# Which queue issues the value pages of the sample sequences in a two-layer decoder step

**Trace summary.** How to read it: one execution, slowest core, us unless ns; L and a number is a source line. 1 busy time by engine, 2 the same in 40 slices (tenths; PEclk the granted TensorE clock), 3 DMA queues, 4 the chain that set the end, 5 groups by cost and what they waited for, 6 DMA issues and landing times.

```text
span 3120.3 us, 57845 instructions
## 1 busy us (share of the span) xinstructions
PE 2733.1 (88%) x21296; PEld 2531.2 (81%) x21296; DVE 1232.2 (39%) x2098; ACT 772.8 (25%) x1076; POOL 159.5 (5%) x299
## 2 busy tenths in 40 slices
PE   5999897987879579999979997979797796799997
PEld 4999796975656569999969996969676566699997
DVE  3333124365633543332153331244646345533312
ACT  2333023220012233322233320232201122333221
POOL 0000001001330000000000000010113200000000
PEclk8999798975555689999969997989655557899998
DMA  6222623212453112222342226233124531122231
GB/s 201 87 87 87 184 87 93 77 41 59 115 168 102 41 53 87 86 87 73 89 142 87 87 87 185 87 89 79 50 59 120 162 92 48 50 86 87 72 92 67
DMA packets 524671, 291.40 MB, mean 93 GB/s; under 512 B 20545, under 2 KB 518882, under 8 KB 524162
## 3 DMA queue, kind: packets, MB, share of 16 engines
q1 hardware_dynamic: 513154, 266.58, 29.3%
q0 software_dynamic: 11392, 23.23, 2.6%
HBM read 285.98 MB, written 3.77 MB: 93 GB/s over the span
## 4 chain that ended last, share of the span: by engine, by line
PE 81%; DVE 6%; issue 4%; DMA 3%; SPq 3%; ACT 2%; DVEq 0%; ACTq 0%; POOL 0%; POOLq 0%
PE ps L610 61%; PE ps L731 5%; PE ps L729 3%; DMA sb_wslot<-w_ada 3%; PE ps L621 2%; PE ps L778 2%; PE ps L805 2%; PE ps L630 1%; PE ps L593 1%; PE ps L788 1%; SPq L458 1%; DVE sb_x L1202 1%; ACT sb_h L907 1%; SPq L456 1%; PE ps L751 1%
## 5 line engine op out<-in xcount | busy, mean ns | idle before, releaser
L610 PE MATMUL ps<-sb_h_lo,sb_w_hi 128*128 128x272 f32 x3360 | 697.2, 289 | 0.0
L917 ACT ACTIVATE sb_w_hi<-sb_wslot 128x1024 fp32r<-128x1024 f32 (+2 forms) x322 | 333.0, 1037 | 1444.8 <-PE ps L610 1310.9
L1153 DVE TENSOR_TENSOR sb_w_lo_ffn<-sb_wslot,sb_w_hi 128x1024 fp32r<-128x1024 f32 (+1 forms) x272 | 324.3, 1195 | 776.5 <-ACT sb_w_hi L917 776.0
L610 PE MATMUL ps<-sb_h_hi,sb_w_hi 128*128 128x272 f32 x2816 | 585.7, 289 | 31.2 <-DVE sb_h_lo L1180 31.2
L610 PE MATMUL ps<-sb_h_hi,sb_w_lo_ffn 128*128 128x272 f32 x2816 | 585.3, 289 | 0.0
L610 PEld LDWEIGHTS ps<-sb_h_lo,sb_w_hi 128*128 128x128 f32 x3360 | 531.8, 190 | 0.0
L610 PEld LDWEIGHTS ps<-sb_h_hi,sb_w_hi 128*128 128x128 f32 x2816 | 445.7, 189 | 32.3 <-issue 32.3
L610 PEld LDWEIGHTS ps<-sb_h_hi,sb_w_lo_ffn 128*128 128x128 f32 x2816 | 442.3, 190 | 0.0
L610 PE MATMUL ps<-sb_act_hi,sb_w_hi 128*128 128x272 f32 x1408 | 294.2, 290 | 11.1 <-DVE sb_w_lo_ffn L1153 11.1
L610 PE MATMUL ps<-sb_act_lo,sb_w_hi 128*128 128x272 f32 x1408 | 293.1, 289 | 0.0
L610 PE MATMUL ps<-sb_act_hi,sb_w_lo_ffn 128*128 128x272 f32 x1408 | 292.8, 289 | 0.0
(11 more groups left out here) (245 smaller groups left out, 3046.7 us busy)
## 6 DMA issues: line engine op xcount, KB each, us to landing
sb_wslot<-ffn_w_gu SPq DMA_DIRECT2D x176, 512.0 KB, 3.7
sb_wslot<-w_ada SPq DMA_DIRECT2D x144, 512.0 KB, 5.1
sb_wslot<-ffn_w_down SPq DMA_DIRECT2D x64, 512.0 KB, 3.8
sb_wslot<-w_in SPq DMA_DIRECT2D x32, 512.0 KB, 3.8
sb_wslot<-ffn_w_down SPq DMA_DIRECT2D x32, 384.0 KB, 3.3
sb_down<-key_pages POOLq DMA_DIRECT2D x128, 96.0 KB, 2.2
sb_down<-key_pages SPq DMA_DIRECT2D x128, 96.0 KB, 2.0
sb_wslot<-w_out SPq DMA_DIRECT2D x16, 512.0 KB, 4.0
```

Of the source, the lines that this page charges most:

```text
L610: last = mm(ps[:, 2 * pair + b, 0:TH], weights, moving[:, kc, b * TH:(b + 1) * TH], start=first, stop=final)
L917: act_fn(w_hi[s][:, 0:rows, 0:cols], wslot[i][:, 0:rows, 0:cols], ACT.Copy).then_inc(w_hi_done.sem, 1)
L1153: v.tensor_tensor(w_lo[s][:, 0:rows, 0:cols], wslot[i][:, 0:rows, 0:cols], w_hi[s][:, 0:rows, 0:cols].bitcast(F32), ALU.subtract).then_inc ...
```

**Timings so far.**

| what | value |
|---|---|
| median of three runs | 3120.13 us (3118.73 to 3126.48) |
| profiled execution, time | 3122.29 us |
| profiled execution, span | 3120.3 us |
| TensorE busy | 2733.1 us, 88% of the span |
| VectorE, ScalarE, GpSimd busy | 39%, 25%, 5% |
| chain that ended last | PE 81%, DVE 6%, issue 4%, DMA 3%, SPq 3%, ACT 2% |
| moved by DMA | 291.40 MB, mean 93 GB/s |

**Task.**

```python
mod = (c @ w_ada_l + b_ada_l).reshape(c.shape[0], N_MOD, -1)      # 1024 x 9216 weights
sh1, sc1, gt1, sh2, sc2, gt2, sh3, sc3, gt3 = [mod[:, m][:, None, :] for m in range(N_MOD)]
x = x + 0.5 * gt1 * rms_norm(swiglu(rms_norm(x, g[0]) * (1 + sc1) + sh1, w_gu[0], w_dn[0]), g[1])
xl, gl, q, k, v, qi, ki, wi = project(rms_norm(x, g[2]) * (1 + sc2) + sh2, w_in_l, pos)
# prompt: for each of 4 blocks of 128 queries, 8 heads over the top 256 keys
idx, valid = select_keys(qi, wi, ki, pos, n_sel)
# samples: 16 pages of 128 past keys and values each, found by page_table
phys = page_table[jnp.arange(DB)[:, None, None], pidx // page]
ks = jnp.where(in_past, cache_k[layer, phys, off], k_new)
vs = jnp.where(in_past, cache_v[layer, phys, off], v_new)
y_att = sparse_attend(q, ks, vs, valid)                           # softmax(q k) v
x = x + gt2 * rms_norm(concat(y_lru, y_att) @ w_o, g[3])
x = x + 0.5 * gt3 * rms_norm(swiglu(rms_norm(x, g[4]) * (1 + sc3) + sh3, w_gu[1], w_dn[1]), g[5])
```

**Modification.** The sync queue no longer issues value pages, and no longer waits for the key products; in that place it issues the remaining three groups of eight `w_ada` tiles in one go. GpSimd's queue issues the pages of all eight sequences, one sequence after the other, and waits for the key products ahead of sequence 5. Destinations, sizes and the work of the other engines are unchanged.

```diff
-        V_POOL = 5
+        IN_ARENA = 5
@@ sync queue
                 pieces(ADA2, ada, first=5 * DC, rounds=RPF)
-                sp.wait_ge(kp_used[0].sem, kp_used[0].at(l, 4))
-                hold(sp, passed[0], kp_used[1].sem, kp_used[1].at(l, 4))
-                for n, s in enumerate(range(V_POOL, NSEQ)):
-                    load_pages(sp, a["v_cache"], l, s * PAGES, 0, PAGES, vpage[s], vp_full[s])
-                    pieces(ADA2, ada, first=5 * DC, start=(n + 1) * RPF, rounds=RPF)
+                pieces(ADA2, ada, first=5 * DC, start=RPF, rounds=3 * RPF)
                 pieces(OUT, w_out)
@@ GpSimd
                 hold(pool, passed[2], arena_free.sem, arena_free.at(l, 1))
-                for s in range(V_POOL):
+                for s in range(NSEQ):
+                    if s == IN_ARENA:
+                        pool.wait_ge(kp_used[0].sem, kp_used[0].at(l, 4))
+                        hold(pool, passed[2], kp_used[1].sem, kp_used[1].at(l, 4))
                     load_pages(pool, a["v_cache"], l, s * PAGES, 0, PAGES, vpage[s], vp_full[s])
 
                 hold(pool, passed[2], max_in.sem, max_in.at(l, 1))
                 nc.gpsimd.partition_all_reduce(mxa, mx, P, RMAX).then_inc(pool_max.sem, 1)
```

**After the run.** Faster: a run takes 1.1% less time than it did.

| | before | after |
|---|---|---|
| median | 3122.24 us (3118.73 to 3126.48, 4 runs) | 3090.04 us (3086.54 to 3092.33, 4 runs) |
| ratio, 95% interval | | 0.9892 (0.988 to 0.9905) |
| span of the profiled execution | 3120.3 us | 3084.9 us |
| chain that ended last | PE 81%, SPq 3%, DMA 3% | PE 84%, SPq 0%, DMA 2% |

A forecast was written before the change was run, and what follows sets the result against it. The prediction took the chain of waits in the prompt heads to run through TensorE, waiting on conditioning loads: 3120 - 33.6 (both waits, two layers) + 1.5 (remainder) gives 3088 us, range 3076 to 3100.

The forecast's parts named there:

- The two waits: Prompt heads, each layer: TensorE's two idle stretches before conditioning products should go, 2 x 16.8 = 33.6 us, all on the path.
- The first block costs 10.9 us a layer, the second the rest, the third nothing: Value-page blocks on the sync queue: first idles TensorE 10.9 us, second the rest of 16.8, third falls under long heads.
- length, not traffic: Sync queue: issuing 16 value pages as one block takes 21.9 us, longer than the ring of four conditioning slots lasts.
- GpSimd has room: GpSimd's queue: 128 pages at 1.43 us end near 997 us, some 29 us before its reduction at about 1026.
- The slower outcome: GpSimd slows to over 1.9 us per page and delays the reduction, 30 us a layer, about 3145 us; chance of slower 0.02.
- The allowance of 1 to 2 us for the first heads: First heads' loads ask 226 GB/s where 145 moved; the full ring should absorb it, with 1 to 2 us allowed.
- The clock: TensorE's granted clock is 0.50 (1.2 GHz) with and without idle stretches, so nothing counted, though a denser stage might earn a little.

**Why the prediction was right.**

The main cause: in the kernel before, the sync queue issued value pages in blocks of 16, each 21 to 22 us long, between groups of weight tiles. Behind the first two blocks of a layer the ring of four tiles ran out before the next tile landed, and TensorE stood 10.9 and 5.9 us, 16.8 us in each layer. After the change no such wait is left in the heads, and the kernel is 32.2 us faster (3122.24 to 3090.04 us).

- **The two waits were the gain: right.** The prediction took the idle time of TensorE before the conditioning products, 2 x 16.8 = 33.6 us, off the time. The stretch from the first of these tiles to the next FFN became 16.6 us shorter in layer 0 and 17.3 in layer 1. It took the idle time of the engine on the path and not the share of the chain. That matters: the chain of the kernel before, over the 105 us from 845 to 950, put 31% on the page issue (two lines of the page loop), or 33 us, twice what TensorE lost there. The chain counts the block from its start at 860.5 us, while TensorE still lived off the ring until 876.1 us.

```profile
by line: SPq L458 16.4%; SPq L456 14.9%; issue 14.6%; PE ps L778 12.3%; PE ps L621 10.8%; PE ps L805 8.9%; DMA sb_wslot<-w_ada 7.3%; PE ps L788 6.5%; PE ps L796 2.5%; PE ps L814 1.6%; SPq L502 1.2%; SPq L462 1.2%; DVE sb_y L1534 0.5%; SPq L
```

- **The first block costs 10.9 us a layer, the second the rest, the third nothing: right.** With the pages of the first block alone put back on the sync queue the kernel took 3111.2 us, with those of the third alone 3091.25 us. No run put the second back alone; its 5.9 us are read from the trace of the kernel before. The blocks are alike; what differs is how long the tiles in the ring last: the heads take 2.9 us in the first query block, 4.0 in the second, 5.0 and 6.1 in the last two. In layer 0 of the kernel before the blocks begin at 860.5, 902.8 and 948.8 us. The tile behind the first block landed 26.4 us after the block began, where the ring lasted 15.6 us; behind the second it was 27.0 against 21.1 us, and behind the third 25.3 us (with 3.8 us to land) against 26.4 us. The differences are the two waits, and 1.1 us to spare. The first two lines below are the landings, the others TensorE's products of the three tiles:

```profile
883.15 3.75 DMA sb_wslot<-w_ada
925.84 3.93 DMA sb_wslot<-w_ada
...
886.94 1.08 PE L621 MATMUL ps<-sb_wslot,sb_cT 128*32 128x128 f32 x16 [10.85 <-DMA sb_wslot<-w_ada]
...
929.82 1.08 PE L621 MATMUL ps<-sb_wslot,sb_cT 128*32 128x128 f32 x16 [5.94 <-DMA sb_wslot<-w_ada]
...
975.22 1.08 PE L621 MATMUL ps<-sb_wslot,sb_cT 128*32 128x128 f32 x16
```

- **Why a block hurts: length, not traffic: right, and now shown.** With all pages left on the sync queue but two after each tile, the kernel took 3090.25 us. With the blocks left in place and the page numbers not fetched from SBUF, so that 16 pages took 11.7 us to issue, it took 3091.43 us. Both move the same bytes on the same queue as before. The move to GpSimd was one of several ways to the same time. The Trainium skill, page "DMA: Bandwidth & Descriptors", section "Issuing engines are not separate DMA queues", says that starting DMAs on several engines saves only the sequencer's time to start them. By that rule, the runs agree: that time is all that was gained. It adds that this time is usually small beside the DMA itself; here it is not, since a page took 1.43 us to issue on the sync queue and a median 1.8 us to land.
- **GpSimd has room: right.** Forecast: 128 pages at 1.43 us each, done near 997 us, 29 us ahead of GpSimd's all-reduce, which follows the pages. Measured: 1.46 us each, the last at 996.5 us, 26 us ahead. The slower outcome was priced at over 1.9 us a page. The room ends sooner: 128 pages fill 186 of some 212 us between the first page and the reduction, so it would start late from 212 / 128 = 1.66 us a page on, an estimate; 1.46 us is 12% below that.
- **The allowance of 1 to 2 us for the first heads: no wait shows it.** They moved 184 GB/s, where the forecast asked for 226, but no wait on a tile is left. The forecast gain was 33.6 - 1.5 = 32.1 us, the medians give 32.2 us, and the changed stretches of the profiled execution give 33.9 us. The runs spread by 5.8 us after and 7.7 us before, so whether the 1.5 us were right can't be told, and the agreement to 0.1 us is luck. The time itself lies 2.0 us above the forecast because the kernel before now has a median of 3122.24 us, where the forecast started from 3120.13 us.
- **The clock: no gain, right.** The granted clock of the heads was 0.50 (1.2 GHz) before and after, also from 869 to 975 us, where TensorE no longer paused.

**What to carry to other kernels.**

Look at a queue that feeds a small ring for long runs of other work between two tiles: such a run is free as long as it and the landing of the tile behind it are over before the consumer has used up what is in the ring. What went beyond was lost microsecond for microsecond in this kernel: 26.4 us met 15.6 us of work in the first query block, and cost 10.9 us; 25.3 us met 26.4 us in the third, and cost nothing. Slots times step is only a first guess: four slots at 2.9 us are 11.6 us, and the ring lasted 15.6 us, since TensorE also had 3.5 us of other products to do there. Spreading the run between the tiles, or making each issue cheaper, worked as well as another engine's queue, and took no room on another engine. A run may also stay where the steps are long, as the third block did. Price it by the consumer's idle time before the tile's product, not by the chain's share of the issuing queue.

**What was not expected of the hardware.**

- A page load on the sync queue took 1.43 us from one to the next, of which the DMA instruction is 0.34 us and the load of the page number from SBUF (TENSOR_LOAD) 0.27 us. Without the fetch, its range check and its arithmetic the same load took 0.76 us. The DMA instruction is a quarter of what the queue pays; the rest is the fetch, register instructions and the gaps between them.
- GpSimd's queue issued the same loads at 1.46 us each, where the sync queue's three blocks took 1.36 to 1.46 us a page, and the rate hardly moved from before (1.44 us) though the first 60 us of heads now moved 169 to 184 GB/s in all.
- TensorE was busy for the whole of 106 us (869 to 975 us) and kept a granted clock of 0.50 (1.2 GHz) through it; the instructions there are products of 0.28 to 1.14 us each with their weight loads. No run here varied this, so the reason stays open.
